# A third weight slab computed as pairs of seven half-sized products, and the small work around it reordered

**Profile.** One profiled execution on the slowest core, in us unless ns is written; L12 is line 12 of the kernel. 1 busy time (PEld: TensorE's weight loads), 2 busy tenths in 40 slices (PEclk: granted clock), 3 DMA queues, 4 the chain that ended last, 5 costly groups with the idle time before them and its releaser, 6 DMA issues.

```text
span 1899.0 us, 22343 instructions
## 1 busy us (share of the span) xinstructions
PE 1777.8 (94%) x9262; PEld 1053.6 (55%) x9262; DVE 651.9 (34%) x1328; ACT 376.9 (20%) x853; POOL 330.0 (17%) x193
## 2 busy tenths in 40 slices
PE   6999999999999988788799999999999998888887
PEld 3595567999634333233266755689995343333323
DVE  2853354565411211111158433435643111121103
ACT  3223334101301010010132242340112110101002
POOL 2520006953100000000035100276610000000000
PEclk9999999999999999999999999999999999999999
DMA  9525152425999999999992244214378999999996
GB/s 386 202 92 223 66 221 80 178 89 211 363 419 427 428 427 428 428 428 428 405 392 100 89 183 177 100 45 177 134 293 342 428 428 428 427 428 426 428 429 269
DMA packets 55717, 553.19 MB, mean 291 GB/s; under 512 B 6080, under 2 KB 10560, under 8 KB 13632
## 3 DMA queue, kind: packets, MB, share of 16 engines
q1 hardware_dynamic: 51840, 549.13, 70.0%
q10 hardware_dynamic: 3776, 2.62, 0.4%
HBM read 547.54 MB, written 4.19 MB: 291 GB/s over the span
## 4 chain that ended last, share of the span: by engine, by line
PE 67%; DMA 30%; DVE 2%; issue 1%; SPq 0%; ACT 0%; DVEq 0%
PE psum L1403 17%; PE psum L1644 14%; DMA ring<-in_w_up 9%; DMA dense<-in_w_down 8%; PE psum L1152 8%; DMA ring<-in_w_gate 8%; PE psum L1154 7%; DMA dense<-in_w_gate 4%; PE psum L1161 4%; PE psum L471 2%; PE psum L1322 2%; PE psum L1111 2%; PE psum L1242 1%; PE psum L1606 1%; PE psum L1498 1%; DMA ring<-in_w_in 1%
## 5 line engine op out<-in xcount | busy, mean ns | idle before, releaser
L1644 PE MATMUL psum<-ring,dense 128*64 128x512 f32 x992 | 223.5, 595 | 34.0 <-DMA ring<-in_w_gate 19.0
L1644 PE MATMUL psum<-dense 128*64 128x512 f32 x704 | 159.2, 596 | 22.6 <-DMA dense<-in_w_gate 16.8
L1644 PEld LDWEIGHTS psum<-ring,dense 128*64 128x64 f32 x992 | 71.0, 137 | 177.3 <-issue 144.5
L1152 PE MATMUL psum<-hT,ring 128*128 128x384 f32 x464 | 153.4, 488 | 0.0
L2513 DVE TENSOR_TENSOR state<-state,psum 128x512 f32<-128x512 f32 x32 | 22.0, 689 | 369.7 <-PE psum L1644 331.7
L888 POOL TENSOR_TENSOR tmp<-square 128x384 f32<-128x384 f32 x5 | 5.0, 997 | 817.8 <-ACT square L1780 817.8
L1154 PE MATMUL psum<-ring,hT 128*128 128x512 f32 x288 | 126.5, 594 | 0.0
L1152 PEld LDWEIGHTS psum<-hT,ring 128*128 128x128 f32 x464 | 87.5, 190 | 60.8 <-issue 1.4
L1644 PEld LDWEIGHTS psum<-dense 128*64 128x64 f32 x704 | 50.5, 137 | 125.6 <-issue 92.2
L2088 ACT ACTIVATE kcT<-psum 32x512 f32<-32x512 f32 x60 | 35.2, 587 | 421.0 <-PE psum L1644 420.6
L2550 DVE COPY decays<-psum 16x512 f32<-16x512 f32 x60 | 41.3, 689 | 218.1 <-PE psum L1644 217.7
(11 more groups left out here) (329 smaller groups left out, 2725.1 us busy)
## 6 DMA issues: line engine op xcount, KB each, us to landing
ring<-in_w_in SPq DMA_DIRECT2D x60, 1024.0 KB, 10.4
dense<-in_w_gate SPq DMA_DIRECT2D x30, 2048.0 KB, 36.8
ring<-in_w_up SPq DMA_DIRECT2D x30, 2048.0 KB, 37.4
ring<-in_w_gate SPq DMA_DIRECT2D x30, 2048.0 KB, 36.4
wide<-in_w_up SPq DMA_DIRECT2D x22, 2048.0 KB, 37.9
dense<-in_w_down SPq DMA_DIRECT2D x20, 2048.0 KB, 40.3
ring<-in_w_mod SPq DMA_DIRECT2D x38, 1024.0 KB, 8.6
ring<-in_w_down SPq DMA_DIRECT2D x18, 2048.0 KB, 39.3
```

Source lines behind the costliest of these rows:

```text
L1152: last = M.matmul(psum[:, bank, 0:T], ring[:, n % RING, k, cols], hT[:, k, :], start=k == 0, stop=k == KD - 1)
L1644: last = M.matmul(psum[HALF * half:HALF * (half + 1), bank, :], lhsT(k), SPARE_BLOCKS[2 * kk + half] if spare else w[:, kk, half * SLAB:(h ...
```

**Timings so far.**

| what | value |
|---|---|
| time, median of 3 runs | 1902.43 us (1901.15 to 1903.16) |
| the profiled execution: its own time, its span | 1900.78 us, 1899.0 us |
| TensorE busy | 1777.8 us, 94% of the span |
| VectorE busy | 651.9 us, 34% |
| ScalarE busy | 376.9 us, 20% |
| GpSimd busy | 330.0 us, 17% |
| chain that ended last | PE 67%, DMA 30%, DVE 2%, issue 1% |
| granted TensorE clock | 0.999 of full speed |

**Reference program.**

```python
def _split_projection(h, w_in):
    z = jnp.einsum('bnd,de->bne', h, w_in)
    aq, ak, av, bq, bk, bv, cq, ck, cv, cg, gates = jnp.split(z, offsets, axis=-1)
...
        h = _rmsnorm(xl, norm_mix[l]) * (1.0 + ml[1]) + ml[0]
        aq, ak, av, bq, bk, bv, cq, ck, cv, cg, gates = _split_projection(h, w_in[l])
        aq = _axial_rope(aq, n_lat)
        ak = _axial_rope(ak, n_lat)
        a_o = _diff_output(_diff_attention(aq, k_all, v_all, lam), diff_norm[l], lam_init)
        b_o = _neighbourhood_attention(bq, bk, bv, cache_b_k[:, l].astype(bq.dtype),
                                       cache_b_v[:, l].astype(bv.dtype), na_rpb[l])
        c_raw, _, _ = _bidirectional_retention(cq, ck, cv, log_gamma, state_c_fwd[:, l], state_c_bwd[:, l])
        xl = xl + ml[2] * _merge(gates, a_o, b_o, c_o, w_proj_a[l], w_proj_b[l], w_proj_c[l], w_out[l])
        h = _rmsnorm(xl, norm_ffn[l]) * (1.0 + ml[4]) + ml[3]
        xl = xl + ml[5] * _expert_choice_ffn(h, w_router[l], w_exp_gate[l], w_exp_up[l], w_exp_down[l])
```

**Patch.**

- Slab 1 is paired too (pairs 0 and 1), so there are six pairs. Both are computed ahead of the attention, behind the first group of slab 2; slab 2 is loaded ahead of slab 1, and its other two groups follow the pairs. The two pairs use other PSUM banks than the later ones.
- VectorE rotates the four query chunks, then ends pair 0, rotates its two chunks, ends pair 1 and rotates the last two. ScalarE takes the decay exponentials and the two copies in turn.
- GpSimd adds the mask to the first bias table (in four parts) right after the weight sums of pairs 0 and 1 and ahead of the decay tables; the sums of pairs 2 and 3 follow, then the second table, then pairs 4 and 5.
- VectorE's small sums for the modulation stand behind the first finished head of the retention instead of ahead of its first scores.

```diff
@@ -44,8 +44,9 @@
 GAIN_BY_ACT = (6, 7)
-FIRST_PAIRED, LAST_PAIRED = 3, 4
-Z_PAIRS = [(slab, p) for slab in (FIRST_PAIRED, LAST_PAIRED) for p in range(2)]
+PAIRED = {1: 12, 3: 4, 4: 16}
+Z_PAIRS = [(slab, p) for slab in PAIRED for p in range(2)]
+PAIRS_AHEAD = 2
...
@@ -185,7 +186,7 @@
         AQ, BQ, CG, AK, BK, CQ, CK = 0, 4, 8, 12, 16, 20, 22
-        ROTATED = [AQ + c for c in range(4)] + [AK + c for c in range(4)]
+        ROTATED = [AQ + c for c in range(4)] + [AK + c for c in (0, 2, 1, 3)]
         v_rows = dense[:, 24 * T:24 * T + 9 * SLAB].rearrange("p (m b e) -> p m b e", m=3, b=NBLK)
...
@@ -260,7 +261,8 @@
         Z_TOKEN_SUMS = [in_chunks(Z_TOKENS[:, n * 768:(n + 1) * 768], 4) for n in range(4)]
-        Z_WEIGHT_SUMS = [[in_chunks(dense[:, c * T + n * SLAB:c * T + (n + 1) * SLAB], 4) for n in range(3)] for c in (CG, CQ)]
+        Z_SUM_PLACES = [dense[:, c * T:c * T + 3 * SLAB] for c in (CG, CQ)]
+        Z_WEIGHT_SUMS = [[in_chunks(Z_SUM_PLACES[i % 2][:, n * SLAB:(n + 1) * SLAB], 4) for n in range(3)] for i in range(len(Z_PAIRS))]
         z_first = square_mem[:, 0:TOKENS]
...
@@ -289,7 +291,8 @@
         def z_pair_banks(i):
-            a, b, c = [Z_PAIR_BANKS[(i + n) % 3] for n in range(3)]
+            banks = S + TR[1:] if i < PAIRS_AHEAD else Z_PAIR_BANKS
+            a, b, c = [banks[(i + n) % 3] for n in range(3)]
             return a, b, c, a
...
@@ -473,7 +476,7 @@
         A_STEPS = UNITS + 2
-        Z_FIRST = 11
+        Z_AHEAD = [0, 1, 2, 3, 8, 9, 10]
         Z_GROUPS = ([(0, j, "T") for j in range(4)] + [(1, j, "T") for j in range(4)]
...
@@ -497,7 +500,7 @@
             m = DENSE_MODS[l]
-            return [[("pair", l, i), ("half", l, i)][h:h + 1] for i in range(len(Z_PAIRS)) for h in range(2)] + [[("z", l, 19 + t)] for t in range(3)] + [
+            return [[("pair", l, i), ("half", l, i)][h:h + 1] for i in range(PAIRS_AHEAD, len(Z_PAIRS)) for h in range(2)] + [[("z", l, 19 + t)] for t in range(3)] + [
                 [("mod", l, m[0]), ("mod", l, m[1])], [("modT", l, m[0]), ("mod", l, m[2])], [("modT", l, m[1]), ("modT", l, m[2])]]
...
@@ -566,7 +569,7 @@
         FIRST_SLABS = [[("mod", 0), ("mod", 2), ("mod", 1), ("w_in", 0), ("mod", 3)], [("mod", 1), ("mod", 3), ("w_in", 0)]]
-        SLABS = [FIRST_SLABS[l] + [("w_in", j) for j in range(1, 6)] + [("mod", j) for j in DENSE_MODS[l][0:MODS_IN_A]]
+        SLABS = [FIRST_SLABS[l] + [("w_in", j) for j in (2, 1, 3, 4, 5)] + [("mod", j) for j in DENSE_MODS[l][0:MODS_IN_A]]
                  + [("w_in", 6), ("w_in", 7), ("mod", DENSE_MODS[l][3]), ("mod", DENSE_MODS[l][4]), ("w_in", 8)] + [("mod", j) for j in DENSE_MODS[l][5:]]
...
@@ -680,7 +683,7 @@
                 eng.wait_ge(z_full, f_of("mod", l, j) + 1)
-            elif kind == "w_in" and j in (FIRST_PAIRED, LAST_PAIRED):
+            elif kind == "w_in" and j in PAIRED:
                 eng.wait_ge(z_pair_full, at(z_pair_full, 7 * (Z_PAIRS.index((j, 1)) + 1)))
...
@@ -919,26 +922,33 @@
                         w = [[z_weight_quarter(layer, slab, p, kh, nh) for nh in range(2)] for kh in range(2)]
-                        sums = Z_WEIGHT_SUMS[p]
+                        sums = Z_WEIGHT_SUMS[i]
                         z_sum(sums[0], w[0][1], w[0][0], ALU.subtract)
+                    def add_window(b):
+
+                        for part in range(4):
+                            rows = bias[b].rearrange("p h (r c) -> p (h r) c", c=GRID_W)[:, 8 * part:8 * (part + 1)]
+                            G.tensor_tensor(rows, rows, c_("window").unsqueeze(1).to_broadcast([P, 8, GRID_W]), ALU.add).then_inc(bias_ready, 1)
+
                     z_pair_weight_sums(0)
                     pool.wait_ge(const_in_sb, 32 + 16 * layer)
+                    pool.wait_ge(bias_in, at(bias_in, 32))
+                    add_window(0)
                     pool.wait_ge(decay_exp, at(decay_exp, 1))
                     G.tensor_tensor(in_decay[:], in_decay[:], bwd_decay[:], ALU.add).then_inc(in_decay_ready, 1)
-                    pool.wait_ge(bias_in, at(bias_in, 32))
-                    for b in bias:
-                        rows = b.rearrange("p h (r c) -> p (h r) c", c=GRID_W)
-                        G.tensor_tensor(rows, rows, c_("window").unsqueeze(1).to_broadcast([P, 32, GRID_W]), ALU.add).then_inc(bias_ready, 1)
                     z_pair_weight_sums(2)
                     z_pair_weight_sums(3)
+                    add_window(1)
+                    for i in range(4, len(Z_PAIRS)):
+                        z_pair_weight_sums(i)
...
@@ -998,6 +1008,7 @@
                     pool.wait_ge(stored, at(stored, 32))
+                    pool.wait_ge(z_pair_full, at(z_pair_full, 7 * len(Z_PAIRS)))
                     first_sums(h_quarter, H_SUMS)
...
@@ -1174,8 +1185,10 @@
                         if i == 0:
+                            pe.wait_ge(z_read, f_of("z", l, 0))
+                        elif i == PAIRS_AHEAD:
                             pe.wait_ge(z_read, f_of("z", l, 10) + 1)
-                        else:
+                        if i >= 1:
                             pe.wait_ge(z_pair_summed, at(z_pair_summed, 4 * i - 3))
...
@@ -1222,7 +1235,12 @@
                         z_first_half(1)
-                    for g in range(Z_FIRST):
+                    for g in Z_AHEAD[0:5]:
+                        z_group(layer, g)
+                    for i in range(PAIRS_AHEAD):
+                        z_pair(layer, i)
+                        z_half(layer, i)
+                    for g in Z_AHEAD[5:]:
                         z_group(layer, g)
...
@@ -1899,16 +1917,19 @@
-                    for g in range(Z_FIRST):
+                    for g in Z_AHEAD[0:5]:
                         read_z(layer, g)
-                        if g == 4:
+                        if g == 3:
                             decay_logs()
-                        if g == 5:
-                            decay_inside()
-                        if g == 6:
-                            decay_across()
+                    decay_inside()
+                    copy_z_first(layer, 0)
+                    decay_across()
+                    copy_z_first(layer, 1)
+                    for g in Z_AHEAD[5:]:
+                        read_z(layer, g)
                     sc.wait_ge(z_read, f_of("z", layer, 10) + 1)
                     sc.dma_start(new_av[layer], v_rows[:, 0, 0, :]).then_inc(v_stored, 16)
+                    sc.wait_ge(z_pair_summed, at(z_pair_summed, 4 * PAIRS_AHEAD))
                     sc.dma_start(new_ak[layer], zT[:, AK:AK + 4, CTX]).then_inc(ko_st, 16)
...
@@ -2185,10 +2206,12 @@
-                    for c in range(8):
+                    def rotate(c):
+
                         if c == 2:
                             decays()
-                        dve.wait_ge(z_read, f_of("z", layer, c) + 1)
+                        if c < 4:
+                            dve.wait_ge(z_read, f_of("z", layer, c) + 1)
                         if c >= 2:
...
@@ -2238,13 +2261,13 @@
                         slab, p = Z_PAIRS[i]
-                        first = ({3: BQ, 4: BK}[slab] + p) * T
+                        first = (PAIRED[slab] + p) * T
                         return dense[:, first:first + 10 * TOKENS].rearrange("p (s t) -> p s t", s=2)[:, :, 0:TOKENS]
                         slab, p = Z_PAIRS[i]
-                        first = ({3: BQ, 4: BK}[slab] + p) * T + TOKENS
+                        first = (PAIRED[slab] + p) * T + TOKENS
                         return dense[:, first:first + 6 * TOKENS].rearrange("p (s t) -> p s t", s=2)[:, :, 0:TOKENS]
...
@@ -2269,11 +2292,19 @@
+                    for c in range(4):
+                        rotate(c)
+                    for i in range(PAIRS_AHEAD):
+                        z_begin_sums(i)
+                        z_end_sums(i)
+                        dve.wait_ge(z_pair_summed, at(z_pair_summed, 4 * i + 4))
+                        rotate(4 + 2 * i)
+                        rotate(5 + 2 * i)
                     for n in range(UNITS):
                         normalise(n)
-                        if n < 2 * len(Z_PAIRS):
-                            (z_begin_sums, z_end_sums)[n % 2](n // 2)
+                        if PAIRS_AHEAD + n // 2 < len(Z_PAIRS):
+                            (z_begin_sums, z_end_sums)[n % 2](PAIRS_AHEAD + n // 2)
                     def center(n, x):
...
@@ -2329,9 +2360,6 @@
                     center(0, value_heads(0))
-                    finish_mods(layer, 4, 9)
-                    finish_scale(layer, scale_ffn_all, slice(32, 40), slice(56, 64)).then_inc(mod2_ready, 1)
-                    dve.wait_ge(mod2_ready, at(mod2_ready, 1))
...
@@ -2356,6 +2384,10 @@
                             head_done(m - 2)
+                        if m == 2:
+                            finish_mods(layer, 4, 9)
+                            finish_scale(layer, scale_ffn_all, slice(32, 40), slice(56, 64)).then_inc(mod2_ready, 1)
```

(9 more changed lines are left out.)

**After the run.** The kernel now needs 0.63% more time.

The changed kernel took 1913.65 us (median of 4 runs, 1912.84 to 1914.91) against 1901.79 us for the kernel before in the same session: ratio 1.0063, 95% interval 1.0046 to 1.0080. It is 11.9 us slower.

The account below looks back on a forecast made before the run. TensorE was taken to bound the kernel in both layers' first projections. First layer +7.8 us, second layer -0.9, modulation's sums -1.5 gave +5.4 us, thus 1907.8 us; it predicted 1907 us, range 1897 to 1912.

Parts of the forecast that it names:

- The saving of the half-sized products: First projections of both layers: slab 1 as two pairs costs 18.2 us, not 20.6; 2.4 us a layer, 4.9 us in all.
- The modulation's sums: Both layers: they stood ahead of a mask that TensorE awaited for 0.74 us; moving them saves 1.5 us.
- The first layer, forecast at 7.8 us slower: First layer's projection: 10.2 us of added waiting less 2.4 us saved by pairing slab 1, +7.8 us.
- 3 us for ScalarE's copy: First layer: ScalarE's copy of pair 0 ends near 67 us, so TensorE stalls 3 us.
- 7 us for the rotations ahead of pair 1: First layer: rotation 3 ends near 76 us, where TensorE wants pair 1 near 69; 7 us more.
- The decay rates were given 4 us: First layer, VectorE: rotations 0 and 1 end near 60 us, the decay rates near 64.
- The second layer, forecast at 0.9 us faster: Second layer's projection: an estimated stall of 1.5 us against the 2.4 us saved by pairing slab 1, -0.9 us.
- an estimated stall of 1.5 us: Second layer: TensorE has more of slab 0 left to do, so it stalls only 1.5 us.
- The way VectorE and GpSimd hold each other up: VectorE slows while GpSimd adds: four small products take 5.60 us beside it, 1.76 alone; a rotation some 8.2, not 2.7.

**Why the direction was right and the size too small.**

**Main cause.** Pairing the keys gave GpSimd eight more additions of 1.3 to 1.5 us in each layer's first projection, in the microseconds in which VectorE rotates. VectorE's operations with two SBUF inputs wait them out (four small products of a rotation up to 5.6 us instead of 1.76), and TensorE now waits for VectorE in the middle of the projection. The number that shows it: with only those additions shrunk to two columns a chunk (the keys are then wrong), and the mask, the waits and the number and sizes of TensorE's products left as in the changed kernel, it took 1895.56 us, against 1913.65 us with them and 1901.7 us before the change. Where GpSimd's mask on the first bias table stands adds to it: put back behind the decay tables, it gave 1908.28 us.

**The saving of the half-sized products, 4.9 us in two layers, was right.** It is there once VectorE is not held up: in the kernel with the shrunk additions the two stretches from the first product behind the prologue to the first scores were 2.3 and 2.8 us shorter than before, 5.1 us.

**The modulation's sums, 1.5 us, came in part.** The 0.74 us that TensorE was idle ahead of the retention's masked product is gone in both layers. But from the first scores to that product the changed kernel was only 0.3 us faster than before in each layer: TensorE now waits 0.47 us for ScalarE's reading of slab 2 behind the first scores. With the additions shrunk, that wait was absent, and the same way was 0.6 and 0.7 us shorter than before. That kernel's total fits: 5.1 + 1.3 = 6.4 us from the profiled stretches, 6.2 us measured (1901.72 - 1895.56). The move was not run by itself.

**The first layer, forecast at 7.8 us slower, measured 7.4 us slower, by luck in part.** The forecast had 10.2 us of waiting at full clock: 3 us for ScalarE's copy and 7 us for the rotations ahead of pair 1. The trace has 4.61 + 2.38 = 7.0 us idle, and then three blocks of four half-sized products that took 2.93 + 4.37 us where they take 1.46 + 2.76 at full clock: 3.1 us more. The waits were overestimated by about as much as the clock was left out. The decay rates were given 4 us and took 7.6, and the exponentials ahead of ScalarE's copy waited for them. The granted clock in the stretches behind the waits was 0.66 and 0.63. The Trainium skill (TensorE: Matmul & The Clock Gate, section "What's actually happening") has two levels, 1.2 and 2.4 GHz, the lower when the array has been idle; the trace agrees, with 0.50 in the second layer's stretch and twice the time per product.

**The second layer, forecast at 0.9 us faster, was 6.6 us slower. This is the step that failed.** The forecast had an estimated stall of 1.5 us there, since TensorE has more of slab 0 left to do. TensorE was idle for 6.69 us, and its next eight half-sized products took 5.49 instead of 2.76 us. TensorE did have 5.2 us more of slab 0 than in the first layer, but VectorE's first sum of pair 0 came later too: 37.7 us behind the stretch's start, against 34.5 in the first layer. Rotation 2, which ran in 2.7 us in the first layer while GpSimd was idle, took 5.3 us here beside the end of the mask and the decay tables, and the decay rates took 8.7 us. These are nine operations, most of them on eight columns or fewer. Such a one takes about 0.17 us alone and took up to 1.2 us beside GpSimd; for this layer the forecast had no term for them. And the lost clock was not in the sum.

With the mask on the bias tables put back behind the decay tables the last two of the small operations fell to 0.17 us, rotation 2 ran alone, pair 0's sums began 6.2 us sooner, and the kernel took 1908.28 us. With the waits in both layers filled with products of constants, the eight products behind the second layer's wait took 2.87 us and that layer's stretch was 2.9 us shorter. The kernel's median hardly moved (1913.09 us); the first layer's stretch gave 0.4 us back, and where the rest went stays open.

**The way VectorE and GpSimd hold each other up was read rightly from the kernel before.** The Trainium skill (SBUF — State Buffer, section "Who interferes with whom") says that a VectorE instruction with two SBUF inputs contends with a GpSimd instruction that reads SBUF, and one with a single SBUF input outside the two-port modes does not. The traces agree: rotations slow down, while beside a GpSimd addition a sum of pair 0 with one input in PSUM took 0.56 us and a reduction 0.29 us. The small operations with a scalar that took 0.92 to 1.2 us there also fit that page, which lets tensor_scalar take the shared ports.

**The order of VectorE's queue was not the cause.** With the decay rates moved behind pair 0's sums TensorE went through both pairs of the second layer without a wait, and then stood idle 4.81 us ahead of the scores, until the last rotation ended; the kernel took 1913.0 us. This is one other order, not all of them. VectorE is busy 52 of the 59 us between the first product and the first scores of the first layer (44 of 52 us before), and the wait lands wherever TensorE next asks for it. Leaving out the mask (1904.89 us; the second attention's scores then lack it) freed the second layer only: in the first layer GpSimd took up the next pair's sums earlier, beside the rotation that TensorE was waiting for.

**What to carry to other kernels.**

Before giving GpSimd more to add, sum up what VectorE does with two SBUF inputs in the same stretch, down to operations on a few columns, and price each, as an estimate, at the length of one GpSimd instruction: an engine that was busy 44 of 52 us had no room for it. Where TensorE is made to wait some microseconds, count the slow products behind the wait as well. A saving on the bounding engine is worth having only if the helper work it needs runs in a stretch where the other engines have time.

**What the runs showed that was not expected.**

- VectorE operations on 128x8 elements took 1.2 us beside GpSimd additions of 128x512 and 0.17 us without them: what counts is the length of the other engine's instruction, not their own. In the kernel before, where the masks were two instructions of 4.7 us, the four small products of the rotation beside them took 11.9 us.
- In the changed kernel TensorE's wait of 2.38 us, 4.3 us after one of 4.61 us, was followed by 4.2 us at a granted clock of 0.63. A wait of 6.69 us was followed by 5.4 us at 0.50.
- A wait on TensorE that is shortened can come back. With the mask left out, the first layer's wait for the copy shrank from 4.61 to 0.85 us; pair 0's earlier end let GpSimd start pair 2's additions 4.6 us earlier behind the stretch's start, the rotation that pair 1 waited for took 8.1 us instead of 6.2, and the wait ahead of pair 1 grew from 2.38 to 5.77 us.
